# Input projections in three float32r passes, values spilled to DRAM, and merge transposes two tiles behind, in a hybrid encoder layer

## The chip, the core and the metric

The kernel runs on one core of a Trainium2 chip. The metric is the device time of one execution in microseconds. A core has TensorE (matmuls, PE in the rows; its weight loads are PEld), VectorE (DVE), ScalarE (ACT), GpSimd (POOL) and SyncE (SP), each with its own queue of instructions worked in order, and 16 DMA engines. Engines wait for each other through semaphores.

## The reference, cut to what matters

One encoder layer on x of 1024 tokens by 1024 channels, all float32:

```python
proj = x @ w_in[l]                                  # 3584 + 16 gate + 2048 branch-gate columns
da_q, da_k, da_v, ml_q, ml_k, ml_v, ml_o, ml_g, br_g = jnp.split(proj, split_at, axis=-1)
y_attn = diff_attention(rope(da_q), rope(da_k), da_v, ...)          # 4 heads, two softmax maps
y_mlstm = mlstm_branch(ml_q, ml_k, ml_v, ml_o, ml_g, ...)           # conv + silu on q, k; sigmoid(ml_o)
gates = jax.nn.sigmoid(br_g.reshape(B, S, N_BRANCH, D))
merged = gates[:, :, 0] * (y_attn @ w_branch_attn) + gates[:, :, 1] * (y_mlstm @ w_branch_mlstm)
x = layer_norm(DN_ALPHA * x + merged @ w_out, ln1_g, ln1_b)
x = layer_norm(DN_ALPHA * x + peer(x), ln2_g, ln2_b)                # product-key retrieval
```

## The kernel before

The layer runs as stages with a barrier between them: projections, attention, mLSTM (in two parts), merge (in two parts), routing, experts. The last two take most of the time and are not touched.

**Projections** (`project_stage`, lines 1013 to 1240). x lies transposed in SBUF as `x_t`, 8 slices `k` of 128 channels by 1024 tokens; it is the tile `mix_t`, which attention later overwrites with its output. The seven blocks of 512 weight columns come one after the other into two buffers `w[0]`, `w[1]` of 2 MB. The work is a fixed list of units, each filling one of eight PSUM banks: 16 conv units (block 0 and 1; 128 channels as weights, 512 tokens as columns), one gates unit (8 token tiles by 8 slices, 16 columns each, line 1138), then 16 rope units (blocks 2 and 3; a token tile as weights, 512 weight columns as columns), with a transposing "turn" unit of four 128x128 transposes (line 1144) two rope units behind, and 8 units each of `v`, `ml_v` and `ml_o` (blocks 4 to 6). A large unit is 8 float32 matmuls (lines 1129 and 1133). ScalarE evicts conv, rope, `v` and `ml_o` banks (lines 1174, 1181, 1183, 1185); VectorE does the convolution (five steps of 128x1024 per channel group, lines 1205 and 1207), the rotary part and the `ml_v` and turn banks. The values stay in SBUF: `qkv["v"]`, `ml["v"]`, `ml["o"]`.

**Attention** loads two small parameters on SP, computes scores from `q_t` and `k_t`, and first reads the values in `apply(0)` (line 1326).

**Merge**, first part: gates of the branches in three float32r passes (lines 1742 to 1744), since a float32 number is split into a high part, its float32r rounding (ScalarE, `high_part`, line 1735), and a low part, the rest (VectorE, `low_part`, line 1739); high x high + high x low + low x high is summed in PSUM. Beside them, plain float32 matmuls for the branches (line 1797). Second part, the out projection: `w_out` is split the same way; then per token tile `t` TensorE makes 48 passes of 512 columns and after them the transposes `turn(t - 1)` of the normalised tile before (line 1892). ScalarE's queue per tile: the high part of tile t+1 (`tokens_high`, line 1914), the square root (line 1924), the copy of the transposed tile t (line 1927). VectorE's: the low part of tile t+1 (line 1936), then the layer norm of tile t (lines 1954 to 1967) in one of two row buffers `r_row`.

## Time and profile before

| | us |
|---|---|
| median of 3 runs | 3761.61 (3758.36 to 3764.79) |
| the profiled execution | 3761.87 |
| its span, first to last instruction | 3760.1 |
| mean granted TensorE clock | 0.941 |

| stage, us from the start | length |
|---|---|
| projections | 0 to 431.7 |
| attention | 431.7 to 617 |
| mLSTM | 617 to 835 |
| merge, branch gates | 835 to 1160 |
| merge, out projection | 1160 to 1297 |
| routing and experts | 1297 to 3760 |

The profile is of one execution. A granted clock of 1.00 is 2.4 GHz and 0.50 is 1.2 GHz. In the timeline a matmul's printed duration overlaps with the next one's, so the distance between starts is the pace. A float32 matmul of the program is recorded as two instructions, a float32r pass as one.

### The profile page before, as it was taken

How to read it: one execution, taken by the hardware profiler on the slowest of the kernel's cores; microseconds unless marked ns; L12 is line 12 of the kernel's file. 1: busy time of each engine (PE TensorE's matmuls, PEld its weight loads, DVE VectorE, ACT ScalarE, POOL GpSimd, SP SyncE). 2: the span in 40 equal slices, each digit the busy share in tenths (PEclk: the TensorE clock that was granted, in tenths of full speed). 3: DMA queues.
4: the chain of work that ended last, by engine and by line, in shares of the span. 5: the costliest groups of instructions: out<-in, count | busy, mean ns of one | idle time of the engine just before them, and what ended most of it. 6: DMA issues, size and time to landing. Idle time of an engine off the chain costs nothing. (4 is left out here: it accounts for less than half of the span.)

```text
span 3760.1 us, 36949 instructions
## 1 busy us (share of the span) xinstructions
PE 3367.7 (90%) x12149; PEld 1988.8 (53%) x12149; DVE 2486.9 (66%) x5265; ACT 772.0 (21%) x1754; POOL 1549.1 (41%) x1296
## 2 busy tenths in 40 slices
PE   8999996968998759999999767799999999999995
PEld 3544474555666545555555356455555555555552
DVE  3220395562113489879997589588888878788767
ACT  0011384422111112222222387200000000000000
POOL 0000000000000058877777535355566666665664
PEclk9899997878998879999999887899999999999997
DMA  3010000002112389999999779999999999999995
GB/s 116 23 45 23 2 1 1 1 10 89 47 56 78 108 317 345 345 351 352 361 344 346 264 243 337 353 385 397 386 399 397 396 395 396 393 395 396 401 395 218
DMA packets 380639, 931.17 MB, mean 248 GB/s; under 512 B 30276, under 2 KB 168772, under 8 KB 380488
## 3 DMA queue, kind: packets, MB, share of 16 engines
q0 software_dynamic: 184320, 671.17, 47.0%
q1 hardware_dynamic: 196168, 258.16, 19.7%
q8 instruction: 74, 1.21, 0.1%
q14 instruction: 77, 0.63, 0.0%
HBM read 893.30 MB, written 35.91 MB: 247 GB/s over the span
## 5 line engine op out<-in xcount | busy, mean ns | idle before, releaser
L725 PE MATMUL experts_h_ps<-all_mix_t,experts_g_build 128*128 128x384 f32 x2048 | 682.8, 487 | 20.5 <-DMA experts_g_build<-gates_by_expert 20.5
L733 PE MATMUL experts_y_ps<-experts_g_build,experts_weighed_e 128*128 128x512 f32 x1536 | 680.2, 592 | 0.6 <-DVE experts_weighed_e L870 0.6
L243 POOL DMA_INDIRECT route_u_rows<-in_u,route_expert x256 | 304.9, 1191 | 801.9 <-DVE route_expert L134 700.5
L662 POOL DMA_INDIRECT experts_u_rows<-in_u,experts_expert_now x384 | 466.1, 1214 | 354.6 <-DVE experts_dots L876 232.2
L662 POOL DMA_INDIRECT experts_v_rows<-in_v,experts_expert_now x384 | 457.0, 1190 | 317.6 <-DVE experts_acc L885 210.7
L725 PEld LDWEIGHTS experts_h_ps<-all_mix_t,experts_g_build 128*128 128x128 f32 x2048 | 389.8, 190 | 320.0 <-issue 61.5
L876 DVE CUSTOM_DVE_ANT_0 experts_u_rows<-experts_u_rows,experts_x_mid 128x1024 f32<-128x1024 f32 x384 | 460.8, 1221 | 133.2 <-DMA experts_u_rows<-in_u,experts_expert_now 130.7
L885 DVE SCALAR_TENSOR_TENSOR experts_acc<-experts_v_rows,experts_weight,experts_acc 128x1024 f32<-128x1024 f32 x384 | 492.6, 1283 | 83.9 <-DMA experts_v_rows<-in_v,experts_expert_now 60.4
L298 PE MATMUL route_y_ps<-route_v_rows,route_diag 128*128 128x512 f32 x1024 | 456.0, 597 | 26.8 <-DMA route_v_rows<-in_v,route_expert 20.3
L733 PEld LDWEIGHTS experts_y_ps<-experts_g_build,experts_weighed_e 128*128 128x128 f32 x1536 | 291.7, 190 | 341.6 <-issue 306.1
L243 POOL DMA_INDIRECT route_v_rows<-in_v,route_expert x256 | 304.6, 1190 | 82.4 <-issue 62.5
L298 PEld LDWEIGHTS route_y_ps<-route_v_rows,route_diag 128*128 128x128 f32 x1024 | 189.8, 191 | 261.3 <-issue 253.6
L419 DVE CUSTOM_DVE_ANT_0 route_u_rows<-route_u_rows,route_x_tile 128x1024 f32<-128x1024 f32 x256 | 297.7, 1221 | 15.4 <-DMA route_u_rows<-in_u,route_expert 15.4
L1133 PE MATMUL proj_bank<-proj_w,all_mix_t 128*128 128x512 f32 x640 | 280.1, 597 | 0.0
L786 ACT ACTIVATE experts_g_build<-experts_h_ps 128x384 f32<-128x384 f32 x128 | 62.9, 492 | 1012.1 <-PE experts_h_ps L725 1012.1
L268 PEld LDWEIGHTS route_q_ps<-all_mix_t,route_w_q 128*128 128x128 f32 x2048 | 241.7, 195 | 29.1 <-issue 29.1
L1506 POOL MEMSET m_rows_zeros<- 4x1024 f32 x1 | 0.9, 941 | 617.8 <-POOLq L1000 617.8
L268 PE MATMUL route_q_ps<-all_mix_t,route_w_q 128*128 128x128 f32 x2048 | 243.6, 278 | 8.2 <-DMA route_w_q<-in_w_q 8.2
L709 PE MATMUL experts_h_ps<-experts_hot 128*128 128x128 f32 x768 | 153.1, 361 | 76.2 <-ACT experts_hot L764 76.0
L1742 PE MATMUL merge_bank<-merge_x_high,merge_w_high 128*128 128x512 f32 x384 | 162.9, 424 | 52.5 <-DVE merge_x_low L1739 34.3
L1133 PEld LDWEIGHTS proj_bank<-proj_w,all_mix_t 128*128 128x128 f32 x640 | 121.6, 192 | 147.7 <-issue 147.7
L709 PEld LDWEIGHTS experts_h_ps<-experts_hot 128*128 128x128 f32 x768 | 130.9, 258 | 98.7 <-ACT experts_hot L764 98.7
(277 smaller groups left out, 3825.7 us busy)
## 6 DMA issues: line engine op xcount, KB each, us to landing
experts_g_build<-in_u_t SPq DMA_DIRECT2D x128, 512.0 KB, 7.3
experts_g_build<-in_v SPq DMA_DIRECT2D x128, 512.0 KB, 9.9
gates_by_expert<-experts_g_build SPq DMA_DIRECT2D x6, 4096.0 KB, 29.7
experts_g_build<-gates_by_expert SPq DMA_DIRECT2D x64, 384.0 KB, 8.2
proj_w<-in_w_in SPq DMA_DIRECT2D x6, 2048.0 KB, 7.6
merge_w_raw<-in_w_in SPq DMA_DIRECT2D x16, 512.0 KB, 5.7
route_w_q<-in_w_q SPq DMA_DIRECT2D x8, 1024.0 KB, 13.0
experts_u_rows<-in_u,experts_expert_now POOLq DMA_INDIRECT x384, 8.1
```

The costliest lines, as they stand in the source:

```text
L243: nc.gpsimd.indirect_dma_start(rows[:, :], None, table, bass.IndirectOffsetOnAxis(ap=routes["expert"][:, t, at:at + 1], axis=0)).then_inc( ...
L268: last = nc.tensor.matmul(q_ps[:, p, :], w_q[:, k, (2 * h + p) * P:(2 * h + p + 1) * P], x1t[:, k, t * P:(t + 1) * P], start=(k == 0), sto ...
L298: last = nc.tensor.matmul(y_ps[c][:, :], diag[:, s % DIAG_RING, :], v_rows[(n * TOPK + s) % V_RING][:, c * HALF:(c + 1) * HALF], start=(n ...
L419: v.tensor_tensor_reduce(out=u_rows[(n * TOPK + s) % U_RING][:, :], in0=u_rows[(n * TOPK + s) % U_RING][:, :], in1=x_tile[:, t, :], scale= ...
L662: nc.gpsimd.indirect_dma_start(rows[q % RING][:, :], None, table, bass.IndirectOffsetOnAxis(ap=expert_now[m][:, s:s + 1], axis=0)).then_in ...
L709: last = nc.tensor.matmul(h_ps[n % 2][:, at], hot[n % 2][:, 0, at], hot[n % 2][:, 1, at], start=True, stop=True)
L725: last = nc.tensor.matmul(h_ps[e % 2][:, 0:N_DENSE], u_e(e, k), x1t[:, k, DENSE_START:SEQ], start=(k == 0), stop=(k == KT - 1))
L733: last = nc.tensor.matmul(y_ps[t][c][:, :], weighed_e[e % 2][:, t * P:(t + 1) * P], v_e(e, c), start=False, stop=final)
L876: v.tensor_tensor_reduce(out=u_rows[q % RING][:, :], in0=u_rows[q % RING][:, :], in1=x_mid[:, m, :], scale=1.0, scalar=0.0, op0=ALU.mult, ...
L885: v.scalar_tensor_tensor(acc[:, m, :], v_rows[q % RING][:, :], weight[:, m, s:s + 1], acc[:, m, :], ALU.mult, ALU.add).then_inc(v_read, 1)
L1133: last = nc.tensor.matmul(bank[:, :], x_t[:, k, t * P:(t + 1) * P], w[b % 2][:, k, :], **flags)
L1742: nc.tensor.matmul(out, lhs_high, rhs_high, start=start, stop=False)
```

## The change

Three things are done.

1. **Projections.** `high_part`, `low_part` and `three_passes` move out of the merge stage and are now used here too. x lands in the tiles of `q_t` and `k_t` (`x_raw`), is split per half of the tokens and slice into `x_high` and `x_low`; a weight block lands in the single buffer `w_raw` and is split into the single pair `w_high`, `w_low`. All projection matmuls, the gates' too, become three float32r passes. For every later block, ScalarE and VectorE split it in eight pieces (slice by slice) ahead of handling the last unit of the block before, each piece as soon as that unit's passes of the slice are done (`spent`).
2. **Values.** `v`, `ml_v` and `ml_o` banks are evicted into three staging tiles `out`, stored to DRAM from SP and loaded again at the start of attention: 2 MB for attention's `v`, 16 loads of 256 KB for the mLSTM. `apply(0)` waits for `v_in`. The column of ones of `ml["v"]` is set by GpSimd in attention. `mix_t` is now allocated after the projections.
3. **Out projection.** `turn(t - 2)` instead of `turn(t - 1)` on TensorE, the copy of tile `t - 1` instead of `t` on ScalarE, and three row buffers instead of two.

```diff
+def high_part(nc, high, value):
+    return nc.scalar.activation(high, value, ACT.Copy)
+def low_part(nc, low, value, high):
+    return nc.vector.tensor_tensor(low, value, high.bitcast(F32), ALU.subtract)
+def three_passes(nc, out, lhs_high, lhs_low, rhs_high, rhs_low, start, stop):
+    nc.tensor.matmul(out, lhs_high, rhs_high, start=start, stop=False)
+    nc.tensor.matmul(out, lhs_high, rhs_low, start=False, stop=False)
+    return nc.tensor.matmul(out, lhs_low, rhs_high, start=False, stop=stop)
...
-    w = [st.sb(f"w{r}", [P, KT, WIDTH]) for r in range(2)]
+    x_high, x_low = (st.sb(f"x_{part}", [P, KT, SEQ], F32R, side="right") for part in ("high", "low"))
+    w_raw = st.sb("w_raw", [P, KT, WIDTH])
+    w_high, w_low = (st.sb(f"w_{part}", [P, KT, WIDTH], F32R) for part in ("high", "low"))
+    OUT = 3
+    out = [st.sb(f"out{r}", [P, WIDTH]) for r in range(OUT)]
...
+            for b in range(1, len(blocks)):
+                sp.wait_ge(lows, pieces(b, 0) if b > 1 else FIRST_PIECES)
+                sp.dma_start(w_raw[:, :, :], w_view[:, :, blocks[b]:blocks[b] + WIDTH]).then_inc(w_in, 16)
+                if b >= 5:
+                    store_outs(b - 1)
+            store_outs(len(blocks) - 1)
+            for r in range(OUT):
+                sp.wait_ge(out_stored[r], 16 * len(outs[r::OUT]))
...
+                    elif kind == "conv" and which == (1, 0):
+                        pe.wait_ge(lows, FIRST_PIECES)
+                    elif first:
+                        pe.wait_ge(lows, pieces(b, k) + 1)
...
+                        last = three_passes(nc, bank[:, :], w_high[:, k, cols], w_low[:, k, cols],
+                                            x_high[:, k, halves(half)], x_low[:, k, halves(half)], *ends)
...
+                            last = three_passes(nc, bank[:, t * 16:(t + 1) * 16], x_high[:, k, rows], x_low[:, k, rows],
+                                                gates_high[:, k, :], gates_low[:, k, :], k == 0, k == KT - 1)
...
+            act.wait_ge(w_first, 16)
+            high_part(nc, w_high[:, :, 0:P], w_raw[:, :, 0:P]).then_inc(highs, 1)
+            for half in range(2):
+                act.wait_ge(x_in[half], 16 * KT)
+                for k in range(KT):
+                    high_part(nc, x_high[:, k, halves(half)], x_raw(k)[:, halves(half)]).then_inc(highs, 1)
+            act.wait_ge(w_in, 16)
+            high_part(nc, w_high[:, :, P:WIDTH], w_raw[:, :, P:WIDTH]).then_inc(highs, 1)
             act.wait_ge(small_in, SMALL)
+            high_part(nc, gates_high[:, :, :], gates_raw[:, :, :]).then_inc(highs, 1)
+            def next_block_high(b):
+                act.wait_ge(w_in, 16 * (b + 1))
+                for k in range(KT):
+                    if k < KT - 1:
+                        act.wait_ge(spent, (KT - 1) * (b - 1) + k + 1)
+                    else:
+                        act.wait_ge(filled, last_of_block[b - 1] + 1)
+                    high_part(nc, w_high[:, k, :], w_raw[:, k, :]).then_inc(highs, 1)
             for i, (kind, which, engine) in enumerate(units):
+                b = block_of(kind, which)
+                if b is not None and i == last_of_block[b] and b + 1 < len(blocks):
+                    next_block_high(b + 1)
...
-                    nc.scalar.activation(qkv["v"][:, which, :], bank[:, :], ACT.Copy).then_inc(act_copied, 1)
+                    n = out_place[kind, which]
+                    at_least(act, out_stored[n % OUT], n // OUT * 16)
+                    nc.scalar.activation(out[n % OUT][:, :], bank[:, :], ACT.Copy).then_inc(act_copied, 1)
...
+            sp.dma_start(qkv["v"][:, :, :], spilled["v"].rearrange("(t p) c -> p t c", p=P)).then_inc(v_in, 16)
+            for t in range(TILES):
+                rows = slice(t * P, (t + 1) * P)
+                sp.dma_start(ml["v"][:, t, :, 0:ML_DIM], spilled["ml_v"][rows, :].rearrange("p (h e) -> p h e", h=ML_HEADS)).then_inc(ml_in, 16)
+                sp.dma_start(ml["o"][:, t, :], spilled["ml_o"][rows, :]).then_inc(ml_in, 16)
...
             def apply(n):
+                if n == 0:
+                    pe.wait_ge(v_in, 16)
...
                 last.then_inc(full, 1)
-                if t >= 1:
-                    turn(t - 1)
+                if t >= 2:
+                    turn(t - 2)
+            turn(TILES - 2)
             turn(TILES - 1)
...
                 nc.scalar.activation(rstd[:, 1:2], rstd[:, 0:1], ACT.Sqrt).then_inc(rooted, 1)
-                for half in range(2):
-                    act.wait_ge(turned, 2 * t + half + 1)
-                    nc.scalar.activation(mix_t[:, 4 * half:4 * half + 4, t * P:(t + 1) * P],
-                                         bank[4 + half][:, :].rearrange("p (k c) -> p k c", k=4), ACT.Copy).then_inc(turn_copied, 1)
+                if t >= 1:
+                    take_turned(t - 1)
+            take_turned(TILES - 1)
...
-                at_least(dve, stored[t % 2], 16 * (t // 2))
-                at_least(dve, turned, 2 * (t - 1))
-                r = r_row[t % 2]
+                at_least(dve, stored[t % ROWS], 16 * (t // ROWS))
+                at_least(dve, turned, 2 * (t - ROWS + 1))
+                r = r_row[t % ROWS]
```

The instructions on TensorE around the gates unit, whose bank is `proj_bank0`; first before:

```order
L1129 MATMUL proj_bank6<-all_mix_t,proj_w1 128x512 x8
L1129 MATMUL proj_bank7<-all_mix_t,proj_w1 128x512 x8
L1138 MATMUL proj_bank0<-proj_w_gates,all_mix_t 128x16 x64
L1133 MATMUL proj_bank1<-proj_w0,all_mix_t 128x512 x8
L1133 MATMUL proj_bank2<-proj_w0,all_mix_t 128x512 x8
```

and in the changed kernel, the end of the last conv unit and the start of the gates unit:

```order
L1024 MATMUL proj_bank7<-proj_x_high,proj_w_high 128x512
L1025 MATMUL proj_bank7<-proj_x_low,proj_w_high 128x512
L1026 MATMUL proj_bank7<-proj_x_high,proj_w_low 128x512
L1024 MATMUL proj_bank0<-proj_gates_high,proj_x_high 128x16
L1025 MATMUL proj_bank0<-proj_gates_low,proj_x_high 128x16
L1026 MATMUL proj_bank0<-proj_gates_high,proj_x_low 128x16
```

Each k-step of a large unit and each of the 64 small gate matmuls has become three instructions.

ScalarE in the changed projections, from its first instruction to the change from block 0 to block 1 (before, the evictions `proj_x_pad<-proj_bank` stood there alone):

```order
L1015 ACT_TABLE_LOAD
L1015 ACTIVATE proj_w_high<-proj_w_raw 128x8x128
L1015 ACTIVATE proj_x_high<-da_q_t 128x512 x4
L1015 ACTIVATE proj_x_high<-da_k_t 128x512 x4
...
L1015 ACTIVATE proj_w_high<-proj_w_raw 128x8x384
L1015 ACTIVATE proj_gates_high<-proj_gates_raw 128x128
...
L1253 ACTIVATE proj_x_pad1<-proj_bank6 128x512
L1015 ACTIVATE proj_w_high<-proj_w_raw 128x512 x8
L1253 ACTIVATE proj_x_pad1<-proj_bank7 128x512
```

The high parts come ahead of the first eviction, and eight of them between the last two evictions of each block.

ScalarE in the out projection, from the high part of tile 1 (`merge_w_high1`); before:

```order
L1914 ACTIVATE merge_w_high1<-merge_merged 128x8x128
L1924 ACT_TABLE_LOAD
L1924 ACTIVATE merge_rstd<-merge_rstd 128x1
L1927 ACTIVATE all_mix_t<-merge_bank4 128x4x128
L1927 ACTIVATE all_mix_t<-merge_bank5 128x4x128
L1914 ACTIVATE merge_w_high0<-merge_merged 128x8x128
```

and in the changed kernel:

```order
L2031 ACTIVATE merge_w_high1<-merge_merged 128x8x128
L2048 ACT_TABLE_LOAD
L2048 ACTIVATE merge_rstd<-merge_rstd 128x1
L2031 ACTIVATE merge_w_high0<-merge_merged 128x8x128
L2048 ACTIVATE merge_rstd<-merge_rstd 128x1
L2037 ACTIVATE mix_mix_t<-merge_bank4 128x4x128
L2037 ACTIVATE mix_mix_t<-merge_bank5 128x4x128
L2031 ACTIVATE merge_w_high1<-merge_merged 128x8x128
```

The high part of tile 2 now stands ahead of the first copy of a transposed tile; that of tile 3 stands behind it.

## Rows read from the trace of the kernel before

**Rows 1.** Windows by stage: length, busy time and count per engine, clock, DMA share, GB/s.

```profile
0.00:431.70 431.70, 419.84 (x1088) 201.25 (x1088) 80.80 (x164) 41.43 (x62) 0.49 (x9) 0.97 0.13 45
...
835.00:1160.00 325.00, 294.25 (x1045) 199.20 (x1046) 68.12 (x79) 50.28 (x68) 0.00 (x0) 0.94 0.22 65
1160.00:1297.00 137.00, 106.77 (x441) 85.69 (x439) 63.56 (x91) 22.32 (x36) 0.00 (x0) 0.89 0.19 70
```

**Rows 2.** Timeline, TensorE: start, us, engine, line; float32 loads, then float32r passes.

```profile
428.03 0.19 PEld L1133 LDWEIGHTS proj_bank<-proj_w,all_mix_t 128*128 128x128 f32 x1 [0.24 <-issue]
428.46 0.19 PEld L1133 LDWEIGHTS proj_bank<-proj_w,all_mix_t 128*128 128x128 f32 x1 [0.24 <-issue]
...
1132.97 0.39 PE L1744 MATMUL merge_bank<-merge_x_high,merge_w_low 128*128 128x512 f32 x1
1133.20 0.39 PE L1742 MATMUL merge_bank<-merge_x_high,merge_w_high 128*128 128x512 f32 x1
...
1143.17 0.39 PE L1744 MATMUL merge_bank<-merge_x_high,merge_w_low 128*128 128x512 f32 x1
```

**Rows 3.** Windows inside the gates unit, columns as in rows 1.

```profile
122.80:124.80 2.00, 2.00 (x20) 1.98 (x18) 1.11 (x2) 0.60 (x1) 0.00 (x0) 1.00 0.39 44
...
129.80:139.80 10.00, 10.00 (x48) 10.00 (x49) 0.00 (x0) 0.00 (x0) 0.00 (x0) 0.50 0.03 11
```

**Rows 4.** Timeline of the start of the projections; SPq is SyncE issuing a DMA.

```profile
9.53 0.44 SPq L1087 DMA_DIRECT2D proj_w<-in_w_in  x1
...
10.82 49.50 PE L1129 MATMUL proj_bank<-all_mix_t,proj_w 128*128 128x512 f32 x110 [10.82 <-DMA all_mix_t<-in_x_t]
...
26.89 0.60 ACT L1174 ACTIVATE proj_x_pad<-proj_bank 128x512 f32<-128x512 f32 x1 [4.18 <-PE proj_bank L1129]
...
28.48 5.25 DVE L1207 SCALAR_TENSOR_TENSOR ml_q_t<-proj_x_pad,proj_conv_w,ml_q_t 128x1024 f32<-128x1024 f32 x4
```

**Rows 5.** DMA issues: size of each and median us from issue to landing.

```profile
proj_w<-in_w_in SPq DMA_DIRECT2D x6, 2048.0 KB, 7.6
...
x_rows<-merge_w_branch SPq DMA_DIRECT2D x8, 512.0 KB, 2.8
...
proj_w<-in_w_in SPq DMA_DIRECT2D x1, 1536.0 KB, 10.3
```

**Rows 6.** Timeline of the merge stage's start: x split into high and low.

```profile
860.44 7.68 ACT L1735 ACTIVATE merge_x_high<-merge_merged 128x1024 fp32r<-128x1024 f32 x8 [8.37 <-DMA merge_merged<-in_x_t]
861.52 9.17 DVE L1739 TENSOR_TENSOR merge_x_low<-merge_merged,merge_x_high 128x1024 fp32r<-128x1024 f32 x8 [7.13 <-ACT merge_x_high L1735]
```

**Rows 7.** Waits in the projections, then in the merge: total us, times, longest.

```profile
PE proj_bank L1144 <- DVE proj_rot L1222: 1.0, 1, 1.0
...
PE merge_bank L1742 <- DVE merge_w_low L1936: 18.2, 6, 3.0
```

**Rows 8.** Timeline, end of the projections and first use of the values.

```profile
431.66 0.60 ACT L1185 ACTIVATE ml_o<-proj_bank 128x512 f32<-128x512 f32 x1 [6.27 <-PE proj_bank L1133]
...
452.11 1.95 PE L1326 MATMUL attn_o_ps<-da_v,attn_diff_t 128*128 128x128 f32 x16
```

**Rows 9.** Timeline of the out projection: tiles 1 and 2, and the last transposes.

```profile
1188.40 1.03 PE L1892 MATMUL merge_bank<-all_ident,merge_w_branch 128*128 128x128 f32 x8
...
1191.10 1.23 DVE L1936 TENSOR_TENSOR merge_w_low<-merge_merged,merge_w_high 128x1024 fp32r<-128x1024 f32 x1 [6.54 <-ACT merge_w_high L1914]
...
1192.47 0.68 PE L1742 MATMUL merge_bank<-merge_x_high,merge_w_high 128*128 128x512 f32 x1 [3.03 <-DVE merge_w_low L1936]
1192.95 0.63 PE L1743 MATMUL merge_bank<-merge_x_low,merge_w_high 128*128 128x512 f32 x1
1193.37 0.63 PE L1744 MATMUL merge_bank<-merge_x_high,merge_w_low 128*128 128x512 f32 x1
...
1207.76 1.22 DVE L1936 TENSOR_TENSOR merge_w_low<-merge_merged,merge_w_high 128x1024 fp32r<-128x1024 f32 x1 [8.68 <-ACT merge_w_high L1914]
...
1293.91 1.97 PE L1892 MATMUL merge_bank<-all_ident,merge_w_branch 128*128 128x128 f32 x8 [6.06 <-DVE merge_w_branch L1967]
```

More of the change, by code:

```diff
@@ L1075, in emptied, with pieces, x_raw, halves @@
         return sum(e == units[i][2] for _, _, e in units[:i + 1])
+    outs = [(i, kind, which) for i, (kind, which, _) in enumerate(units) if kind in ("v", "ml_v", "ml_o")]
+    out_place = {(kind, which): n for n, (_, kind, which) in enumerate(outs)}
+    GATE_PIECE = 2 * KT + 2
+    FIRST_PIECES = GATE_PIECE + 1
+    def pieces(b, k):
+        return FIRST_PIECES + KT * (b - 1) + k
+    def x_raw(k):
+        return (qkv["q_t"] if k < DA_HEADS else qkv["k_t"])[:, k % DA_HEADS, :]
+    def halves(half):
+        return slice(half * WIDTH, (half + 1) * WIDTH)
     with nc.Block() as block:
@@ L1119, in _ @@
                 b = block_of(kind, which)
-                if kind == "conv" and which[0] == 0:
-                    pe.wait_ge(x_in[which[1]], 16 * KT)
-                elif b is not None and b not in started:
-                    started.add(b)
-                    pe.wait_ge(w_in[b % 2], 16 * (b // 2 + 1))
-                for k in range(KT):
-                    flags = dict(start=(k == 0), stop=(k == KT - 1))
+                first = b is not None and b not in started
+                started.add(b)
@@ L1891, in turn @@
                         k = half * 4 + i
-                        last = nc.tensor.transpose(bank[4 + half][:, i * P:(i + 1) * P], r_row[t % 2][:, k * P:(k + 1) * P], ident[:, :])
+                        last = nc.tensor.transpose(bank[4 + half][:, i * P:(i + 1) * P], r_row[t % ROWS][:, k * P:(k + 1) * P], ident[:, :])
                     last.then_inc(turned, 1)
```

166 lines of the change are left out of this document (103 added, 63 removed).

## The prediction, made before the changed kernel ran

> **What bounds the kernel now.** Read first the table of windows by stage [rows 1]: in the projections TensorE is busy for 419.84 of 431.70 us at a granted clock of 0.97, while VectorE has 80.80 and ScalarE 41.43 us of work and the DMA engines are 13% busy. So the projections last as long as TensorE's instructions do, and there is much room beside them. The stages are separated by barriers, so a microsecond taken off here comes off the end; nothing of the later stages depends on when they start. The out projection, the second half of the merge stage, is different: TensorE is busy for 106.77 of 137.00 us at a clock of 0.89 [rows 1], so waits count there too. Next read the spacing of matmuls (the timeline), not their durations, because they overlap: the duration printed is 0.39 us where the next begins 0.23 us later [rows 2]. Last come the waits [rows 7] and the timeline of one tile of the out projection [rows 9].
>
> **Term 1, the large units.** A unit is one PSUM bank: 8 k-steps of 512 columns. Before, a k-step is one float32 matmul, which the trace shows as two instructions 0.43 us apart [rows 2]. A unit takes 0.60 + 6.27 = 6.87 us, by ScalarE's last eviction and its wait for the bank [rows 8]. The new form is already in the kernel: the merge stage's gates are three float32r passes with the same roles. From the first to the last of the 46 passes shown there are 45 steps in 1143.17 - 1132.97 = 10.20 us, 0.2267 us each [rows 2]; 24 of them are 5.44 us. The projections have 56 such units (16 conv, 16 rope, 24 value and output units). I count 54, the first two being governed by the start (term 3): 54 x (6.87 - 5.44) = 77.2 us less. As a closing sum for before: 54 x 6.87 = 371.0 and the gates' 22.8 us, from 26.89, give 420.7; the last bank is ready at 431.66 [rows 4, 8]. The remaining 11.0 us are the 16 rotary transposes, which don't change, and the return to full clock after the gates.
>
> The row says that three passes cost 0.68 us where one float32 matmul costs 0.86, a fifth less. The Trainium skill (FP8 and Floating Point Precision, TensorE Precision Notes) puts true FP32 at 4 passes through the array, so three passes would save a quarter; by that rule a unit would take 5.15 us and term 1 would be 54 x 1.72 = 92.9 us. The trace has both forms at full clock, and I take its spacing.
>
> **Term 2, the gates unit.** It goes from 64 float32 matmuls of 16 columns (128 instructions) to 192 passes. Here the weight load sets the pace, so fewer columns per pass bring nothing. At full clock the trace has 20 instructions in 2 us, 0.10 each; later, at a granted clock of 0.50 (1.2 GHz), 48 in 10 us, 0.208 each [rows 3]. The clock falls about 4.9 us into the unit. No row shows a float32r matmul of 16 columns; I take the same cost for each pass, as the weight loads of both forms print 0.19 us. Then 49 passes at 0.10 and 143 at 0.208 are 34.7 us against 22.8: 11.9 more. Bounds: all 192 at full clock are 19.2 us (3.6 less than before), all at half clock 39.9 (17.1 more). I choose the middle value, because the same pattern of small matmuls had this course of the clock before.
>
> **Term 3, the start.** Now x must be split before the first pass. The first half of x has landed at 10.82 [rows 4]. From the merge stage, ScalarE makes 8 high parts of 1024 columns in 7.68 us and VectorE 8 low parts in 9.17 [rows 6], 0.94 and 1.12 ns per column. ScalarE: two halves of 4096 columns each, 3.8 us apiece, to 18.5. The other three quarters of the first weight block land at 9.53 + 10.3 = 19.8 [rows 4, 5]; 3072 columns take 2.9 us, to 22.7, and then VectorE 3.4 us, to 26.1; with the small gate weights 26.5. The second channel group waits for that. TensorE does its first two units from about 12 to 25, inside this, and goes on at 26.5. Before, the third unit began at 26.9, when the second bank was ready [rows 4]. So the start is 0.4 us better, and two units of gain are lost in it. Bounds: 3 us either way, as a late landing of the 1.5 MB moves it directly.
>
> **Term 4, the six changes of weight block.** A single high/low buffer replaces two. While the last unit of a block runs, each k slice is overwritten as soon as its passes are done. ScalarE needs about 0.5 us and VectorE 0.6 per 512-column piece, TensorE 0.68 per k-step, so piece 0 is ready some 1.4 us after its old passes, more than 3 us before TensorE asks for it. Cost 0. Queued behind these pieces are ScalarE's evictions, for which eight banks leave room, and VectorE's convolution of a channel group, 5.25 us for four of its five taps [rows 4], once in 10.9 us. If the cover is gone, TensorE waits for one piece, 1.4 us at each of six changes: 8.4. The load of a block starts only once the previous one is split, and takes 7.6 us [rows 5] where there are over 43. At one place a piece is on the path: the last rotary transpose follows the last rope unit closely and already waits 1.0 us in all [rows 7]; ScalarE's last high piece now goes ahead of its copy: 0.6 more.
>
> **Term 5, the spill.** Stores of 256 KB during the projections run beside 13% busy DMA. The last one is open: TensorE's last bank, ScalarE's copy, then the store must land before the barrier. The nearest row is a store of 512 KB, 2.8 us to landing [rows 5]: 2.8 more (bounds 2 and 5). The loads in attention come behind the two small parameter loads on SP. The first reader of the values is the matmul at 452.11, 20.4 us after the last bank [rows 8]; 2 MB take 7.6 us [rows 5]. Hidden: 0, at most 2 if the parameters land later. The 4 MB for the mLSTM have the whole attention stage. The memset on GpSimd has nothing behind it.
>
> **Term 6, the merge.** Before, TensorE waits six times, 18.2 us, for VectorE's low part of the next tile [rows 7]. In the timeline: transposes of tile 0 behind matmuls of tile 1 at 1188.40, low part at 1191.10, next matmul at 1192.47 after 3.03 us of waiting [rows 9], and then a stretch at half clock. The reason is ScalarE's queue: copy of the transposed tile first, then the high part. The period is 1207.76 - 1191.10 = 16.66 us [rows 9], where 48 passes take 48 x 0.2267 = 10.9. Moving both the transposes and the copy back by one tile doesn't break this loop. The high part of tile 3 now stands behind the copy of tile 0, whose transposes TensorE issues only after the matmuls of tile 2. What is gained is that tile 2 has its high part early: five waits stay of six. That is 16.66 - 10.9 = 5.8 us less. At the end two more groups of transposes stand before the last; they fit into the 6.06 us in which TensorE waits for the last normalisation [rows 9]. The third row buffer changes nothing, since VectorE never waits for a store there.
>
> **Sum.** -77.2 + 11.9 - 0.4 + 0.6 + 2.8 - 5.8 = -68.1 us. The profiled execution took 3761.9 us, 0.3 above the median shown; 3761.9 - 68.1 = 3693.8, so about 3694.
>
> **The rivals.**
> Slower than before: the projections run at 1.2 GHz. Cold passes are 0.42 us apart (1192.95 to 1193.37) [rows 9]. At 0.427, 54 units would take 54 x (24 x 0.427 - 5.44) = 259 us longer, 3953 in all. It decides from 68 / 259 = 26% of the stage cold. It would need pauses again and again, as in the out projection; the merge gates in three passes had 0.94 over their whole window [rows 1], and term 4 finds no pause.
> The block changes are not covered: 8.4 us more, 3702. For it: VectorE has a convolution in hand at the first two changes. Against: it is free about 1 us into the last unit's splitting.
> The gates unit stays at full clock: 34.7 - 19.2 = 15.5 less, 3678. Against: its clock fell before with the same pattern.
> The quarter of the page instead of the fifth of the rows: 15.7 less, 3678 too. Against: 45 steps at 0.2267.
> The merge change does what its words suggest and all six waits go: 5 x 5.8 = 29 less, 3665. Against: the order of ScalarE's queue.
> The merge change does nothing, because some other wait takes the place of the one that goes: 3700.
>
> **How the numbers follow.** Forecast 3694: 75%. Uncovered block changes 9%, full-clock gates 5%, all merge waits gone 3%, merge without effect 3%, the page's quarter 2%, cold projections 3%. The unknown costs make the forecast's own spread 3683 to 3706: gates to 39.9 gives 5 more, start 3, tail and parameters 4; below, the start 3 and part of the gates' 15. The range 3681 to 3707 takes in the block changes, the gates at full clock only in part, and leaves out the merge and the cold case. A measurement of this kernel tells about 0.2%, 7.5 us, from no change. Only the cold rival comes near that or beyond: faster 0.96, same 0.01, slower 0.03.
>
> **What would show it.** The last bank of the projections ready near 366 instead of 431.66; passes 0.227 us apart; 192 gate passes in about 35 us with the clock at 0.50 for most; the third unit starting at 26 to 27; no wait of TensorE at a block change over 0.5 us; attention starting some 3 us after the last eviction rather than at once; in the out projection five waits of 3 us of TensorE for VectorE's low part, and none ahead of tile 2; from routing on, windows as long as before. A longer gates unit, a clock under 0.95 in the projections or waits on the split pieces would prove it wrong.

## The result and the profile after

The changed kernel takes 3708.46 us, the median of 3 runs (3701.01 to 3708.58), against 3761.61: a ratio of 0.9849 with a 95% interval of 0.983 to 0.9868, so 50 to 64 us less. The forecast was 3694 with 3681 to 3707. The sign held, and so did most of the mechanisms; one, the pace of a pass, did not. The gain is smaller than forecast, and the median lies 1.5 us above the upper end of the range. The profiled execution is the fastest of the three, 3701.01 us with a span of 3699.2; it is 60.9 us shorter than the profiled one of before, where the sum said 68.1. The comparisons of stages below are between these two executions.

The windows of the changed kernel, by stage and part of stage (columns as in rows 1: length, busy time and count per engine, granted clock, DMA share, GB/s):

```profile
0.00:378.70 378.70, 363.91 (x1600) 300.02 (x1600) 126.28 (x231) 83.15 (x128) 0.40 (x8) 0.95 0.19 68
27.24:105.70 78.46, 78.46 (x336) 63.21 (x337) 50.87 (x49) 16.99 (x28) 0.00 (x0) 1.00 0.16 54
105.70:142.70 37.00, 37.00 (x193) 36.96 (x192) 7.45 (x8) 1.29 (x3) 0.00 (x0) 0.56 0.17 57
142.70:378.70 236.00, 234.39 (x1025) 188.96 (x1025) 53.30 (x156) 49.93 (x76) 0.00 (x0) 0.99 0.15 53
...
1109.00:1245.00 136.00, 107.09 (x469) 87.98 (x469) 62.65 (x91) 20.59 (x35) 0.00 (x0) 0.88 0.25 84
```

TensorE still bounds the projections: from its third unit on, at 27.24, it is busy for all but 1.6 us. The split adds 45 us of work to VectorE and 42 us to ScalarE against [rows 1], all beside it. The granted clock is 1.00 up to the gates unit, 0.56 in it, and 0.99 behind it, where the first passes still come at half clock (0.43 us apart up to 147.1 us). So the rival of cold projections is out.

Now the timeline of TensorE in the changed kernel: conv units, the gates unit with the fall of the clock, a later value unit.

```profile
60.71 0.40 PE L1026 MATMUL proj_bank<-proj_x_high,proj_w_low 128*128 128x512 f32 x1
...
69.11 0.40 PE L1026 MATMUL proj_bank<-proj_x_high,proj_w_low 128*128 128x512 f32 x1
...
105.74 0.17 PE L1024 MATMUL proj_bank<-proj_gates_high,proj_x_high 128*128 128x16 f32 x1
...
110.08 0.36 PE L1024 MATMUL proj_bank<-proj_gates_high,proj_x_high 128*128 128x16 f32 x1
...
142.50 0.36 PE L1026 MATMUL proj_bank<-proj_gates_high,proj_x_low 128*128 128x16 f32 x1
142.72 0.77 PE L1024 MATMUL proj_bank<-proj_w_high,proj_x_high 128*128 128x512 f32 x1
...
349.71 0.40 PE L1024 MATMUL proj_bank<-proj_w_high,proj_x_high 128*128 128x512 f32 x1
...
359.78 0.40 PE L1025 MATMUL proj_bank<-proj_w_low,proj_x_high 128*128 128x512 f32 x1
```

The main reading is here. The conv passes are (69.11 - 60.71) / 36 = 0.2333 us apart and those of the rope and value units (359.78 - 349.71) / 43 = 0.2342 us, where the merge stage, before and after, has 0.2267 [rows 2]. The gates unit takes 142.72 - 105.74 = 37.0 us: 39 steps of 0.111 at full clock, then 152 of (142.50 - 110.08) / 152 = 0.2133 at half.

The start, the end of the projections and the first work of attention:

```profile
27.24 0.50 PE L1024 MATMUL proj_bank<-proj_x_high,proj_w_high 128*128 128x512 f32 x1 [1.15 <-DVE proj_gates_low L1020]
...
378.73 0.60 ACT L1268 ACTIVATE proj_out<-proj_bank 128x512 f32<-128x512 f32 x1 [5.02 <-PE proj_bank L1026]
379.35 0.32 SPq L1126 DMA_DIRECT2D spilled_ml_o<-proj_out  x1
382.39 0.33 SPq L1392 DMA_DIRECT2D attn_lam_in<-in_da_lambda  x1
```

The last bank is ready at 378.73 instead of 431.66 [rows 8], 52.9 us earlier (forecast about 366). Attention's first DMA stands 3.7 us behind it: the last copy and the store's landing are on the path.

The waits of TensorE in the changed kernel up to routing, the rows that answer to rows 7 (total us, times, longest):

```profile
PE merge_bank L1024 <- DVE merge_w_low L2059: 15.2, 5, 3.0
...
PE proj_bank L1200 <- DVE proj_rot L1325: 1.6, 1, 1.6
```

Five waits instead of six in the out projection, and no wait for a piece of a weight block. The first of the five, in the timeline:

```profile
1141.32 1.03 PE L2008 MATMUL merge_bank<-all_ident,merge_w_branch 128*128 128x128 f32 x8
...
1141.95 1.08 ACT L2037 ACTIVATE mix_mix_t<-merge_bank 128x512 f32<-128x512 f32 x2 [8.04 <-PE merge_bank L2008]
1142.92 1.06 ACT L2031 ACTIVATE merge_w_high<-merge_merged 128x1024 fp32r<-128x1024 f32 x1
1144.01 1.22 DVE L2059 TENSOR_TENSOR merge_w_low<-merge_merged,merge_w_high 128x1024 fp32r<-128x1024 f32 x1 [6.54 <-ACT merge_w_high L2031]
...
1145.38 0.47 PE L1024 MATMUL merge_bank<-merge_x_high,merge_w_high 128*128 128x512 f32 x1 [3.03 <-DVE merge_w_low L2059]
```

It is the chain of [rows 9]: transposes, ScalarE's copy, only then the high part, the low part, TensorE's next tile.

### The profile page after: what moved, and what is told of

It is laid out like the page before. It is cut to its first block and busy times, and to the rows that moved or that the text cites. A ratio compares the mean times of both kernels' runs of the same rounds, so it can differ in the third digit from the quotient of the medians.

```text
span 3699.2 us, 38176 instructions
## 1 busy us (share of the span) xinstructions
PE 3309.6 (89%) x12661; PEld 2090.0 (56%) x12661; DVE 2533.3 (68%) x5332; ACT 813.1 (22%) x1821; POOL 1541.9 (42%) x1296
## 5 line engine op out<-in xcount | busy, mean ns | idle before, releaser
L725 PE MATMUL experts_h_ps<-mix_mix_t,experts_g_build 128*128 128x384 f32 x2048 | 684.4, 488 | 21.0 <-DMA experts_g_build<-gates_by_expert 21.0
L725 PEld LDWEIGHTS experts_h_ps<-mix_mix_t,experts_g_build 128*128 128x128 f32 x2048 | 391.4, 191 | 320.4 <-issue 62.9
L268 PEld LDWEIGHTS route_q_ps<-mix_mix_t,route_w_q 128*128 128x128 f32 x2048 | 241.7, 195 | 28.8 <-issue 28.8
L268 PE MATMUL route_q_ps<-mix_mix_t,route_w_q 128*128 128x128 f32 x2048 | 243.6, 278 | 7.9 <-DMA route_w_q<-in_w_q 7.9
L348 ACT ACTIVATE route_diag<-all_ident,route_weight 128x128 f32<-128x128 f32 x256 | 97.7, 399 | 280.4 <-PE route_y_ps L298 273.8
L1025 PE MATMUL merge_bank<-merge_x_low,merge_w_high 128*128 128x512 f32 x384 | 153.5, 400 | 0.0
```

What stands on the lines that cost most here:

```text
L268: last = nc.tensor.matmul(q_ps[:, p, :], w_q[:, k, (2 * h + p) * P:(2 * h + p + 1) * P], x1t[:, k, t * P:(t + 1) * P], start=(k == 0), sto ...
L725: last = nc.tensor.matmul(h_ps[e % 2][:, 0:N_DENSE], u_e(e, k), x1t[:, k, DENSE_START:SEQ], start=(k == 0), stop=(k == KT - 1))
L1025: nc.tensor.matmul(out, lhs_high, rhs_low, start=False, stop=False)
```

## The experiments

The runs, with the time from the timed runs, the last bank of the projections ready (ScalarE's last eviction) and the length of the merge stage (its first weight DMA to the first matmul of the routing scores) from each profiled execution. In profiles of code that a run left alone the stage lengths repeat within 0.4 us in the merge of the changed kernel and within 3.7 in that of the kernel before; whole times carry 0.2%, about 7.5 us. So effects of a few us are read from the stages.

| run | median us | ratio to before, 95% | last bank | merge |
|---|---|---|---|---|
| before | 3761.61 | | 431.66 | 469.1 |
| changed | 3708.46 | 0.9849 [0.983, 0.9868] | 378.73 | 458.8 |
| e1 x moved by 32 bytes | 3704.18 | 0.9836 [0.9821, 0.9852] | 378.39 | 459.1 |
| e2 gates unit float32 | 3688.81 | 0.98 [0.9782, 0.9817] | 363.59 | 459.0 |
| e3 high part first | 3683.47 | 0.9786 [0.9769, 0.9803] | 378.76 | 438.0 |
| e4 merge undone | 3712.21 | 0.9849 [0.9828, 0.9871] | 378.74 | 465.9 |
| e5 x moved by 352 bytes | 3698.5 | 0.9827 [0.981, 0.9843] | 372.08 | 458.8 |
| e6 before, all merge tiles moved | 3766.95 | 0.9998 [0.9988, 1.0008] | 432.06 | 468.9 |
| e7 block changes uncovered | 3721.46 | 0.988 [0.9861, 0.9898] | 392.45 | 458.9 |
| e8 e3 with merge undone | 3688.94 | 0.9798 [0.9782, 0.9815] | 380.05 | 438.3 |
| e9 before, merge weights moved | 3770.69 | 1.0023 [1.0013, 1.0032] | 430.41 | 475.8 |
| e10 x moved by 96 bytes | 3696.97 | 0.9821 [0.9806, 0.9836] | 370.21 | 459.0 |
| e11 three edits together | 3657.16 | 0.9719 [0.9706, 0.9732] | 356.65 | 438.1 |
| e12 before, projection weights moved | 3761.85 | 0.9997 [0.9988, 1.0007] | 430.87 | 465.4 |

### The spacing of the passes: e1, e5, e10, e6, e9, e12

The largest miss first. Instructions, shapes and types of a pass are those of the merge stage; what differs is where the tiles lie. From the layout of the built programs, start bytes per partition:

```
changed kernel   proj_x_high 196576, proj_x_low 163808   96 past a multiple of 128
                 proj_w_high 103552, proj_w_low 119936   0 past a multiple of 128
merge, before    x_high 83072, w_high 189568             0 past a multiple of 128
```

Within 512 bytes, x of the changed kernel starts at 480 (in e1 at 448, in e5 at 128, in e10 at 384), and the weights at 128. In the merge stage before, both start at 128.

e1 moves x by 32 bytes, so that it starts at a multiple of 64:

```diff
     with ExitStack() as ctx:
+        Stage(nc, ctx, "pad").sb("pad", [P, 8], side="right")
         consts = shared(nc, ctx)
```

> The changed kernel with one unused tile of 32 bytes per partition allocated first on the right side of SBUF, so that the high and low parts of x, the mixed tile and the spilled values begin at multiples of 64 bytes instead of 32 bytes past one. Nothing else differs. In the changed kernel the passes of the projections are 0.2333 us (conv units) to 0.2344 us (units that stream the weights) apart, where the same passes are 0.2267 us apart in the merge stage, whose tiles all begin at multiples of 64 bytes. Theory A, the start addresses of the operands cost it: the passes of the projections go to 0.227 us, the last bank is ready near 369 instead of 378.7 us, the whole execution 9 to 10 us shorter (more where routing and the experts, which read the mixed tile, gain too). Theory B, the spacing comes from what else works beside the passes or from the place of the tiles as a whole: spacing and time unchanged, last bank at 378.7 within 1 us.

A conv stretch of e1, TensorE's timeline:

```profile
60.39 0.39 PE L1025 MATMUL proj_bank<-proj_x_low,proj_w_high 128*128 128x512 f32 x1
...
70.47 0.39 PE L1024 MATMUL proj_bank<-proj_x_high,proj_w_high 128*128 128x512 f32 x1
```

44 steps in 10.08 us, 0.2291 each instead of 0.2333; in the later units 0.2334 instead of 0.2342. Two thirds of the way to 0.2267 in one kind of unit, a tenth in the other; that is some 2 us, of which 0.3 show at the last bank. Place counts, but a multiple of 64 bytes is not the point. e5 moves x by 352 bytes (`[P, 88]` in the same line): x and weights then start at the same place within 512 bytes.

> The changed kernel with one unused tile of 352 bytes per partition in place of the 32 bytes of the first experiment: the high and low parts of x then begin at a multiple of 128 bytes, and at the same place within 512 bytes as the weights and as all tiles of the merge stage. With 32 bytes (a multiple of 64) the spacing of the passes had gone from 0.2333 to 0.2289 us in the conv units and only from 0.2344 to 0.2334 in the rope and value units. Theory A, a coarser alignment sets the rest: 0.2267 to 0.2275 us in all units, the last bank near 369 us, 9 us less than the changed kernel. Theory B, 64 bytes were all that alignment gives, and the rest is another cost of the projections (another stretch of weights that is read, the split pieces and stores beside it): 0.229 and 0.233 us as with 32 bytes, last bank at 378.

Measured: 0.2267 us in every stretch at full clock, last bank at 372.08, 6.6 us earlier. Theory A holds for the spacing; of the 9 us expected the rest stayed mostly with two things outside it. The third unit began 0.5 us later (27.78). And the gates unit took 142.72 - 104.08 = 38.6 us instead of 37.0, as the clock fell 2.4 us into it, where in the changed kernel it fell 4.2 us into it. e10, with 96 bytes (`[P, 24]`), leaves the operands 256 bytes apart, and so tells 512 bytes from a shorter unit:

> The changed kernel with an unused tile of 96 bytes in place of 352: the parts of x and the weights then start at the same place within 128 bytes, but 256 bytes apart within 512. With 352 bytes (no distance within 512) all units ran at 0.2267 us, with 32 bytes (64 apart within 128) at 0.2289 and 0.2334. Theory A, 128 bytes are the unit that counts: 0.2267 us everywhere, last bank near 372 us. Theory B, it is 512 bytes: 0.228 us or more, last bank between 373 and 378 us.

The same stretch of value units as above, in e10:

```profile
350.06 0.39 PE L1026 MATMUL proj_bank<-proj_w_high,proj_x_low 128*128 128x512 f32 x1
...
359.81 0.39 PE L1024 MATMUL proj_bank<-proj_w_high,proj_x_high 128*128 128x512 f32 x1
```

43 steps in 9.75 us, 0.2267 each, and the last bank at 370.21: 8.5 us less, with a gates unit of 37.8 us. So a distance of 256 bytes costs nothing. It is a multiple of 128 and of 256 alike: theory A holds against 512 bytes, but the run does not tell 128 from 256. The whole is 0.9821 [0.9806, 0.9836] of before, against 0.9849 for the changed kernel; the intervals overlap, the stage does not leave it open.

Is it the start of each tile, or the distance between the two that are read together? e6 moves all tiles of the merge stage of the kernel before by 32 bytes, e9 only those behind x:

```diff
     # e6
+    st.sb("pad", [P, 8])
     x_low, x_high = st.sb("x_low", [P, KT, SEQ], F32R), st.sb("x_high", [P, KT, SEQ], F32R)
     # e9
     x_low, x_high = st.sb("x_low", [P, KT, SEQ], F32R), st.sb("x_high", [P, KT, SEQ], F32R)
+    st.sb("pad", [P, 8])
```

> The kernel before, with one unused tile of 32 bytes per partition first in the merge stage, so that all its tiles lie 32 bytes further and none of those that TensorE reads begins at a multiple of 64 bytes. Theory A, a start that is no multiple of 64 bytes costs every float32r pass, wherever the tile lies: the gates passes of the merge stage go from 0.2267 to 0.233 us or more, the stage at least 5 us longer (1152 passes). Theory B, the spacing in the projections comes from the stage and not from the start addresses: 0.2267 us as before, no difference in time.

> The kernel before, with the unused tile of 32 bytes per partition placed between the high and low parts of x and the other tiles of the merge stage: x lies where it did, the weights 32 bytes further. With all tiles moved together the spacing had stayed at 0.2267 us. Theory A, what counts is the distance between the start of the stationary and of the moving operand within 128 or 512 bytes, not the start of either: the gates passes go from 0.2267 to 0.233 us or more, the merge stage 5 to 8 us longer (1152 passes in both halves). Theory B, neither start nor distance matters here, and the projections differ in something else: 0.2267 us, no difference in time.

The gates passes of the merge stage, TensorE's timeline of e6:

```profile
1132.97 0.39 PE L1745 MATMUL merge_bank<-merge_x_high,merge_w_low 128*128 128x512 f32 x1
...
1143.17 0.39 PE L1745 MATMUL merge_bank<-merge_x_high,merge_w_low 128*128 128x512 f32 x1
```

and of e9:

```profile
1131.69 0.40 PE L1743 MATMUL merge_bank<-merge_x_high,merge_w_high 128*128 128x512 f32 x1
...
1137.99 0.40 PE L1743 MATMUL merge_bank<-merge_x_high,merge_w_high 128*128 128x512 f32 x1
```

e6: 45 steps in 10.20 us, 0.2267, as in [rows 2], although all of its tiles start 32 bytes past a multiple of 128. My alignment theory falls there. e9: 27 steps in 6.30 us, 0.2333, and the merge stage takes 475.8 us, 6.8 more than before and 10.4 more than e12 with the same merge code; 1152 passes by 0.0066 are 7.6. The whole is slower too, 1.0023 [1.0013, 1.0032], where e6 is at 0.9998. What counts is the distance between the stationary and the moving tile, and not the start of either.

Written as the start of the moving tile less that of the stationary one, within 128 bytes, the runs have 0.2267 us at 0 (merge stage, e5, e6, e10), 0.2333 at 96 (the conv units, where x moves, and e9), 0.2342 at 32 (the units that stream the weights), and 0.2291 and 0.2334 at 64 (the two kinds of unit in e1). The two values at 64 show that the distance within 128 bytes is not the whole rule. Within 256 bytes those two are 64 and 192; whether that parts them or the kind of unit does, no run shows. No run has the operands of a float32r pass 128 bytes apart, so what is shown to be free is 0 and 256.

e12 asks whether float32 matmuls pay it as well; it puts the same tile ahead of the weight buffers of the projections of the kernel before.

```diff
+    st.sb("pad", [P, 8])
     w = [st.sb(f"w{r}", [P, KT, WIDTH]) for r in range(2)]
```

> The kernel before, with the unused tile of 32 bytes per partition first among the tiles of the projection stage: x lies where it did, the two weight buffers 32 bytes further within 128 bytes. The projections are still float32 matmuls. In the merge stage the same distance had taken float32r passes from 0.2267 to 0.2333 us. Theory A, the distance lengthens every matmul instruction of 512 columns by the same 0.007 us: spacing of the float32 instructions 0.436 to 0.437 us in place of 0.430, last bank 5 to 6 us later (896 instructions) at 437 to 438 us. Theory B, it costs only where a weight load of another tile stands beside every 0.23 us of streaming, so float32 matmuls, with a load in half as many places, lose less than 0.002 us each: last bank within 1.5 us of 431.66.

Weight loads near the end of the projections of e12:

```profile
428.95 0.19 PEld L1134 LDWEIGHTS proj_bank<-proj_w,all_mix_t 128*128 128x128 f32 x1 [0.24 <-issue]
429.38 0.19 PEld L1134 LDWEIGHTS proj_bank<-proj_w,all_mix_t 128*128 128x128 f32 x1 [0.24 <-issue]
429.81 0.19 PEld L1134 LDWEIGHTS proj_bank<-proj_w,all_mix_t 128*128 128x128 f32 x1 [0.24 <-issue]
```

0.43 us as in [rows 2], the last bank within 0.8 us of before: theory B. So the price falls on float32r passes, whose weight loads of 0.19 us follow each other every 0.23 us, and not on float32 instructions, with a load of 0.19 every 0.43. That load and stream meet at the memory is an explanation that fits; no run shows it directly. The Trainium skill (TensorE: Matmul & The Clock Gate, Step-by-step: what each phase is for) says that the two operands come through independent read ports and that a weight load takes no bandwidth from the running matmul. By that rule e9 would have been at 0.2267; the measurement, 0.2333, decides.

### The gates unit: e2

```diff
-                            last = three_passes(nc, bank[:, t * 16:(t + 1) * 16], x_high[:, k, rows], x_low[:, k, rows],
-                                                gates_high[:, k, :], gates_low[:, k, :], k == 0, k == KT - 1)
+                            last = nc.tensor.matmul(bank[:, t * 16:(t + 1) * 16], x_raw(k)[:, rows], gates_raw[:, k, :],
+                                                    start=(k == 0), stop=(k == KT - 1))
```

> The changed kernel with only the gates unit as 64 float32 matmuls of 16 columns on the unsplit x and gate weights, as before the change. In the changed kernel this unit takes 37.0 us, before 22.8. Theory A (a pass of 16 columns costs the same in either form, and three passes are 1.5 times the instructions): the unit goes back to 22.8 to 23 us, 14 us less in all, and nothing else moves. Rival B (the unit's price is set by the clock it is granted, not by the count): the granted clock differs and the unit lies far from 23 us, over 28 or under 18.

The window of the unit in e2:

```profile
105.70:127.90 22.20, 22.20 (x131) 22.15 (x129) 7.63 (x8) 1.48 (x3) 0.00 (x0) 0.64 0.28 95
```

The next unit starts at 127.82, so the unit takes 22.1 us, as before the change, and the last bank is 15.1 us earlier. Theory A. Term 2 was right in kind: splitting matmuls of 16 columns into three passes is a loss, since a pass costs the same as one instruction of the float32 form (48 in 10 us at half clock in both kernels). The weight loads fill 36.96 of the changed unit's 37.00 us, which fits the forecast's reason that they set the pace; no run separates them from another fixed cost of an instruction.

### The out projection: e4, e3, e8

e4 undoes the move of the transposes (and has two row buffers again):

```diff
-                if t >= 2:
-                    turn(t - 2)
-            turn(TILES - 2)
+                if t >= 1:
+                    turn(t - 1)
...
-                if t >= 1:
-                    take_turned(t - 1)
-            take_turned(TILES - 1)
+                take_turned(t)
```

> The changed kernel with the change of the out projection undone: transposes one tile behind, two row buffers. Theory A, the move of the transposes is worth one wait and one stretch at half clock: six waits of VectorE's low part again (18.2 us in place of 15.2), the stage and the whole 5.8 to 8 us longer. Rival B, the stretch from the first matmul of the out projection to its end differs for another reason (the course of the clock before it): less than 2 us longer.

Waits of TensorE in the out projection of e4:

```profile
PE merge_bank L1024 <- DVE merge_w_low L2056: 18.2, 6, 3.0
...
PE merge_bank L2008 <- DVE merge_w_branch L2087: 6.1, 1, 6.1
```

Six waits again, and the merge stage 7.0 us longer. The whole time does not resolve it (0.9849 both times); the stage does. e3 leaves the transposes two tiles behind and changes ScalarE's order:

```diff
+            tokens_high(1)
             for t in range(TILES):
-                if t + 1 < TILES:
-                    tokens_high(t + 1)
                 act.wait_ge(var_done, t + 1)
                 nc.scalar.activation(rstd[:, 1:2], rstd[:, 0:1], ACT.Sqrt).then_inc(rooted, 1)
+                if t + 2 < TILES:
+                    tokens_high(t + 2)
                 if t >= 1:
                     take_turned(t - 1)
```

> The changed kernel with one move in ScalarE's queue of the out projection: the high part of tile t + 2 is made right after the square root of tile t, ahead of the copy of the transposed tile t - 1, for all tiles. The transposes stay two tiles behind. Theory A, the queue order on ScalarE causes TensorE's five waits of 3.0 us: all five go, tiles follow each other 11 to 12 us apart instead of 15.0 to 16.7, the stage is 15 to 25 us shorter. Rival B, VectorE's own queue (the normalisation of the tile ahead of the low part) holds the low part back anyway: the waits stay within 0.5 us of 3.0, time unchanged.

The timeline of one tile in e3:

```profile
1134.12 0.20 ACT L2047 ACTIVATE merge_rstd<-merge_rstd 128x1 f32<-128x1 f32 x1 [9.73 <-DVE merge_rstd L2086]
1134.23 1.05 ACT L2031 ACTIVATE merge_w_high<-merge_merged 128x1024 fp32r<-128x1024 f32 x1
...
1137.81 1.22 DVE L2060 TENSOR_TENSOR merge_w_low<-merge_merged,merge_w_high 128x1024 fp32r<-128x1024 f32 x1
...
1141.73 1.03 PE L2008 MATMUL merge_bank<-all_ident,merge_w_branch 128*128 128x128 f32 x8
1142.53 0.48 PE L1024 MATMUL merge_bank<-merge_x_high,merge_w_high 128*128 128x512 f32 x1
```

The low part is there 2.7 us before the transposes begin, and the passes follow them at once. All five waits are gone, and the square roots of two tiles are 1145.01 - 1134.12 = 10.9 us apart: just the 48 passes, as no transposes stand between these two tiles yet. From then on the transposes, and so the tiles, follow each other every 11.8 us (1141.73, 1153.51, 1165.31). The stage is 20.9 us shorter than in the changed kernel. e8 takes e3 and puts the transposes back to one tile behind.

> The changed kernel with the transposes of the out projection put back to one tile behind and two row buffers, and with ScalarE's high part of tile t + 2 ahead of the copy of the transposed tile. Against the run with the same queue order and transposes two tiles behind (20.5 us less than the changed kernel up to the routing stage) it differs only in that distance. Theory A, only ScalarE's order matters: within 2 us of that run, no wait of TensorE for VectorE's low part. Rival B, with one tile between, TensorE comes to the transposes before the normalisation is done, and waits there some 1 us or more per tile and loses its clock: 6 to 12 us longer than that run.

The merge stage is 438.3 us against 438.0: the distance of the transposes is worth nothing once ScalarE's order is right. The only trace of it is the wait ahead of the last transposes, 6.1 us instead of 4.7. The move in the change got one of six waits out of an effect that a change of order removes altogether: against e4, which differs from e8 in ScalarE's order alone, the stage is 465.9 - 438.3 = 27.6 us shorter.

### The cover of the block changes: e7

```diff
-                    if k < KT - 1:
-                        act.wait_ge(spent, (KT - 1) * (b - 1) + k + 1)
-                    else:
-                        act.wait_ge(filled, last_of_block[b - 1] + 1)
+                    act.wait_ge(filled, last_of_block[b - 1] + 1)
```

> The changed kernel with the cover of the six changes of weight block taken away: each of the eight split pieces waits for the end of the block's last unit instead of for its own k-step. Theory A (my working of the cover): TensorE waits some 1.4 us at each of the six changes, for one high piece, one low piece and the two semaphores, 8.4 us in all, and goes on at full clock. Rival B: the pieces come one after the other at a pace slower than TensorE's k-steps, or stand behind evictions and a convolution, and each change costs 3 us or more, 18 us or more in all. Rival C: nothing, because the clock and the evictions hide it.

The timeline of e7 at the first block change:

```profile
63.13 0.47 PE L1024 MATMUL proj_bank<-proj_x_high,proj_w_high 128*128 128x512 f32 x1 [1.60 <-DVE proj_w_low L1020]
```

and behind the last rope unit:

```profile
244.38 4.27 ACT L1015 ACTIVATE proj_w_high<-proj_w_raw 128x512 fp32r<-128x512 f32 x8 [5.51 <-PE proj_bank L1026]
...
248.56 0.57 ACT L1257 ACTIVATE proj_rot<-proj_bank 128x512 f32<-128x512 f32 x1
...
251.04 1.08 PE L1200 MATMUL proj_bank<-all_ident,proj_rot 128*128 128x128 f32 x4 [5.88 <-DVE proj_rot L1322]
```

The last bank comes 13.7 us later, more than A's 8.4 and less than B's 18. At four changes TensorE waits 1.2 to 1.6 us for a low part, 6.0 us in all, so A's price of one piece was near; one change lies behind the gates unit, which needs no block. What I had not priced is the fifth place: the eight high parts (4.27 us) stand on ScalarE ahead of the copy for the last rotary transpose, whose wait grows from 1.6 to 5.9 us. That long wait costs more than its length: the granted clock behind it is 0.50, and the transposes and the nine passes up to 255.75 take 4.7 us where the changed kernel needs 2.6. With the waits (6.0), the longer rotary wait (4.3), this stretch (2.2) and a third unit that began 0.4 us later, 12.9 of the 13.7 us are placed. The cover itself works as the forecast had it, and is worth 13.7 us.

### Together: e11

> The changed kernel with three edits together: the unused tile of 352 bytes, the gates unit as float32 matmuls, and ScalarE's high part ahead of the copy in the out projection. Measured alone up to the routing stage they gave 6.6 us (at the end of the projections), 15.2 us and 20.5 us. Theory A, they add up, since each shortens another stretch of TensorE's work and stages are separated by barriers: 42 us less than the changed kernel up to the routing stage, 3664 to 3668 us. Rival B, part is lost, because after a shorter gates unit or a faster pass the clock falls more or the split pieces are late at the block changes: 3672 us or more.

3657.16 us, 0.9719 [0.9706, 0.9732], and 51 us under the changed kernel's median. In the profiles the last bank is ready at 356.65, 22.1 us earlier (the sum of e5 and e2 is 21.8), and the merge stage takes 438.1, 20.7 less. That is 42.8 us, as theory A has it, and the profiled executions differ by 43.9. The three edits add up; that the medians differ by some 8 us more than the stages do is about what whole times carry, and no stage shows it as a gain.

## Why the prediction was right or wrong

The terms, in us, against the two profiled executions:

| term | forecast | measured | from |
|---|---|---|---|
| 1 large units | -77.2 | -67.8 | 14 x (6.87 - 5.60) + 40 x (6.87 - 5.62) |
| 2 gates unit | +11.9 | +14.2 | 37.0 - 22.8 |
| 3 start | -0.4 | +0.4 | third unit 27.24 against 26.89 |
| 4 block changes, turn | +0.6 | +0.6 | waits 0, 1.6 against 1.0 |
| 5 spill | +2.8 | +2.3 | 3.66 against 1.38 from last bank to attention |
| 6 merge | -5.8 | -10.2, of it -7.0 by e4 | 458.8 against 469.1 |
| other stages | 0 | 0.0 | -0.4, -4.3, +1.2, +3.4 |
| not placed | | -0.4 | |
| sum | -68.1 | -60.9 | 3699.2 - 3760.1 |

**Term 1 is the step that failed.** It forecast -77.2 us and measured -67.8. It took the 0.2267 us of the merge stage for a pass in another stage: right for instruction, shape and type, wrong because the new tiles lie elsewhere. x went to the other side of SBUF and came to lie 96 bytes off the weights within 128; the passes cost 0.2333 and 0.2342. That is 9.4 us; the sum was too hopeful by 7.2, since the merge gave more than forecast. e5 and e10 restore 0.2267 in place, e9 makes the 0.2333 in the merge stage. My own bounds for this term were none: I gave the spacing no range, since the trace had it in 45 equal steps. That is the fault in method: a number that repeats within one stage is no bound for another place.

**The fifth saved.** The row's fifth (0.68 against 0.86 us) held in e5 and e10 and became 0.70 against 0.86 in the changed kernel. The Trainium skill (FP8 and Floating Point Precision, TensorE Precision Notes) puts true FP32 at four passes. The trace agrees as far as that goes, since 0.86 / 4 is 0.215 us per pass. A quarter saved would want 0.215 for a float32r pass too, and the lowest spacing read in these runs is 0.2267.

**Term 2** had the course of the clock nearly right, falling 4.2 us into the unit (4.9 said), and the pace slightly wrong: 0.111 and 0.2133 us per pass between starts, where I had divided window counts (0.10 and 0.208), which count instructions that overlap the edges. At the right pace the forecast's 49 and 143 passes would take 35.9 us, 1.3 more than the 34.7 of the sum; the other 1.0 is that some 40 passes came before the fall and not 49. The place of the fall is not fixed: it came 4.2 us into the unit in the changed kernel, 3.3 in e10 and 2.4 in e5.

**Terms 3, 4 and 5** came out within 0.8 us each. That term 4 is nothing because of its cover, and not because nothing was at stake, e7 shows; the rival's 8.4 us was itself too small.

**Term 6**: five waits remain, for the reason given, ScalarE's queue; e3 shows that reason by removing it. The size was 7.0 rather than 5.8. The further 3.2 us between the two profiles need not be the change's: the merge of the kernel before has 469.1, 468.9 and 465.4 us in three profiles (before, e6, e12). The rival that all waits go needed the order of e3.

**Other stages.** That they come to nothing in the sum is luck. The -4.3 us of the mLSTM is the scatter told below, and the +4.6 of routing and experts lies within the 2445 to 2461 us that these two, untouched, take in the 14 profiles.

**What the whole time adds.** The medians differ by 53.2 us, the profiled executions by 60.9, because the latter of the changed kernel is the fastest of three.

## What to carry to other kernels

When a matmul form is moved to other tiles, look at where both operands start: keep stationary and moving operand of float32r passes a multiple of 256 bytes apart per partition, which here cost one unused tile of 96 bytes and gave back 8.5 us; whether 128 would do, no run shows. Matmuls of very few columns should not be split into passes, since each pass of 16 columns cost as much as one instruction of the float32 form (37.0 us against 22.1). Where two engines hand work round a loop, look first at the order in the middle engine's queue (27.6 us alone, 20.9 on top of the move) and only then at the distance between the steps (7.0, and nothing once the order is right).

## What the runs showed of the hardware

Unexpected: the spacing of float32r passes of 512 columns depends on the distance between the starts of the two operands, and not on the starts themselves (e6). It is 0.2267 us at distances of 0 and 256 bytes (taken within 512), and 0.2291 to 0.2342 at the others that were run. Float32 matmuls stay at 0.43 (e12). In what unit the distance counts, and why the two kinds of unit in e1 differ, is open.

Also unexpected: the mLSTM stage, the same instructions in all profiles, takes either 218.1 to 218.8 us (changed kernel, e1, e2, e3, e9, e11, e12) or 221.7 to 222.7 (before, e4, e5, e6, e7, e8, e10). The windows of the same 80 us of it, e9 first, then e6:

```profile
700.00:780.00 80.00, 72.80 (x365) 49.76 (x365) 45.05 (x114) 29.40 (x64) 0.00 (x0) 0.92 0.00 1
```

```profile
702.05:782.05 80.00, 74.52 (x361) 50.30 (x359) 42.21 (x110) 24.08 (x51) 0.00 (x0) 0.87 0.00 1
```

The granted clock is 0.92 in one and 0.87 in the other, for a kernel that is the same up to there. So 4 us between two single profiles say nothing of a change in an earlier stage.
